# FFN, output and down tiles of a two-layer decoder step: five weight loads per 128 rows in place of six

## The chip, the cores and the metric

One core of a Trainium2 chip runs the whole program. The metric is the device time of one execution in microseconds (us). Engines: TensorE (PE; its weight loads are PEld in the profile), VectorE (DVE), ScalarE (ACT), GpSimd (POOL) and SyncE (SP), which issues most DMAs. Each runs its own list of instructions in order; semaphores join them.

## What is computed

One inference step of a decoder trunk of two layers, on 520 tokens: 512 of a prompt and 8 single tokens of other sequences. Width is 1024, the FFN's is 2816. The change lies in the output projection and the FFN of each layer:

```python
mix = jnp.concatenate([a, m], axis=-1) @ p['w_out']        # 1024 x 1024
x = x + rms_norm(mix, p['g_post_mix'])
h2 = rms_norm(x, p['g_pre_ffn'])
g = h2 @ w_gate                                            # 1024 x 2816
c = conv_b + sum(ext[:, j:j + T] * conv_w[j] for j in range(3))   # ext: two earlier rows, then g
f = (gelu(c) * (h2 @ w_val)) @ w_down                      # 2816 x 1024
x = x + rms_norm(f, p['g_post_ffn'])
```

All inputs and outputs are float32.

## The kernel before

Activations lie transposed: partitions are features, in tiles of 128, and the free dimension is the 520 tokens (`TOK`), cut in two halves of 260 (`HT`), since a PSUM bank holds 512 float32 values. `KD` is 8 (1024 / 128), `NF` is 22 (2816 / 128).

Accuracy near float32 comes from three products of rounded operands. A weight tile W and an activation tile X are each split into an upper part (ScalarE copies it into a rounded float32 type, `upper...`) and a lower part (VectorE subtracts the upper part from the value, `lower...`). For each 128 rows k, `product_in_parts` (L875) adds upper W x upper X, upper W x lower X and lower W x upper X to PSUM, each for both halves: six matmuls of 260 columns, and each loads its 128 x 128 weights again. The two halves of one output tile lie in two neighbouring banks, at columns 0 to 259 of each.

Per layer the stages after attention are:

- Output stage: `mixed_out` makes 8 tiles of 8 steps each. The first 6 are whole; the last 2 are made in halves, so that the norm of the first half can start early. `output_tile` (ScalarE) copies a tile from PSUM to `mo` and writes its squares; VectorE adds up the squares (`add_tile_squares`). TensorE may reuse the banks of a tile when `evac` says that its squares are written.
- FFN loop: `gate_or_value` makes gate tile i, then value tile i, for i = 0 to 21. Tiles 0 and 1 are made in halves while the norms end. `gate_and_value` (L1262) waits ahead of gate tile i for `gate_ev` and ahead of value tile i for `val_used` with count i, which says that value tile i - 1 is consumed. On VectorE `conv_tile` (L2225) multiplies the gate tile by the norm out of PSUM (L2244), makes the convolution (L2248 to L2255), prepares the lower part of the next weights (L2150), multiplies the GELU by the norm (L2261) and by the value tile out of PSUM (L2266, `val_used`). On ScalarE `gate_tile` applies the GELU (L1698) and `upper_weights` makes upper parts of the next weights (L1329 is the shared copy). The weights arrive by DMA in the two slots of `W`, each after the tile that last used the slot.
- Down stage: `down` makes 8 tiles of 22 steps, the first 6 whole, over the upper parts `YH` and lower parts (`lower_y`, L2168) of the 22 FFN tiles y. The first down weights are loaded when value tile 20 is done (L646), made into upper parts by `upper_down_part` (ScalarE) and into lower parts by `lower_down_part` (L2157, VectorE). In down tile 0, step k waits for the lower part of y's tile k, and steps 0, 8 and 16 for parts 0, 1 and 2 of its weights. Four pairs of banks are used in turn.

The orders are written out by hand. At the end of the FFN, ScalarE's is, before:

```python
                upper_weights(NF - 1, NF // 2 - 1, 1, 1)
                gate_tile(NF - 2, 0, False)
                upper_y(range(3, 6))
                upper_down_part(0, 0)
                gate_tile(NF - 1, 1, False)
                upper_down_part(0, 1)
                upper_down_part(0, 2)
                act.wait_ge(*val_used(l, NF))
```

and VectorE's: `conv_tile(NF - 2)`, `lower_y(range(6))`, `conv_tile(NF - 1)` with `lower_down_part(0, 0)` in its middle, `lower_down_part(0, 1)`, `lower_down_part(0, 2)`, `lower_y(range(6, NF))`.

Of the kernel before, what the change touches and what calls it, by code (L numbers as in the profile page):

```python
# [24 lines left out]
P = 128  # L25
# [15 lines left out]
HT = TOK // 2  # L41
NT = SEQ // P
# [118 lines left out]
def build(nc, A, O, scratch, pages):  # L161
# [28 lines left out]
    with ctx:  # L190
# [6 lines left out]
        def rounded(name, shape):  # L197

            return nc.alloc_sbuf_tensor_at(name + "_r", shape, F32R, offset=place[name])

        C = sb("C", [P, NCONST])

        def const(name, rows=P):
# [53 lines left out]
        flat = {n: rounded(n, [P, size]) for n, size in  # L257
                (("W", 2 * NF * P), ("hT", KD * TOK), ("moR", KD * TOK), ("yR", NF * TOK), ("QZC", 4 * TOK),
                 ("SQ", 4 * TOK), ("XPb", 4 * (POOL_BUF + SEQ)), ("QQ", 8 * TOK), ("SEL", 3 * KEYS_ALL),
                 ("NAT", 5 * KVW), ("kid", 10 * HD), ("kT", TOK), ("kiT", TOK))}  # L260
# [82 lines left out]
        ps = ctx.enter_context(nc.psum_tensor("ps", [P, 8, 512], F32))  # L343

# [145 lines left out]
        upd = Signal("upd", 4 * KD)  # L490
        gate_ev = Signal("gate_ev", NF)
# [330 lines left out]
        def _(pe):  # L822
# [52 lines left out]
            def product_in_parts(banks, hi, lo, xhi, xlo, nk, before=None, fs=(0, 1), signal=tile_done):  # L875

                for k in range(nk):
                    if before:
                        before(k)
                    for n, (w, x) in enumerate(((hi, xhi), (hi, xlo), (lo, xhi))):  # L880
                        for f in fs:
                            last = mm(ps[:, banks[f], 0:HT], w(k), half(x(k), f),  # L882
                                      start=(k == 0 and n == 0), stop=(k == nk - 1 and n == 2))
                if signal:
                    last.then_inc(signal.sem, 1)

            def layer(l):
# [296 lines left out]
                def mixed_out(m, fs=(0, 1), before=None, signal=tile_done):  # L1184
                    slot, u = m // 2 % 2, m % 2

                    def part(k):
                        at = 256 * MIX_ORDER[k] + P * u
                        return slice(at, at + P)
                    product_in_parts((2 * u, 2 * u + 1), lambda k: OH[slot][:, part(k)],  # L1190
                                     lambda k: lower_w(slot, part(k).start, part(k).stop),
                                     lambda k: MH[MIX_ORDER[k]], lambda k: tile_of("hT", MIX_ORDER[k]), KD,
                                     before, fs, signal)
# [20 lines left out]
                def gate_or_value(i, u, a, fs=(0, 1), before=None, signal=tile_done, banks=None):  # L1214

                    product_in_parts(banks or gate_banks(0)[a], lambda k: WH[u][:, 1024 * a + P * k:1024 * a + P * (k + 1)],
                                     lambda k: lower_w(u, 1024 * a + P * k, 1024 * a + P * (k + 1)),
                                     lambda k: tile_of("moR", k), lambda k: tile_of("hT", k), KD, before, fs, signal)
# [58 lines left out]
                def down(m, fs=(0, 1), hook=None, signal=tile_done):  # L1277
# [13 lines left out]
                    product_in_parts(down_banks(m), upper, lambda k: lower_w(m % 2, k * P, (k + 1) * P),  # L1291
                                     lambda k: YH[k], lambda k: tile_of("yR", k), NF, there, fs, signal)
# [31 lines left out]
        def _(act):  # L1324
# [53 lines left out]
            def output_tile(l, n, g, k, banks):  # L1378

                act.wait_ge(*tile_done(l, g + 1))  # L1380
                square_free(l, n, 0, k)
                copy(halves(mo[:, k, :]), both(banks))
                nc.scalar.activation(halves(squares_at(n, k)), both(banks), ACT.Square).then_inc(evac.sem, 1)
# [14 lines left out]
            def layer(l):  # L1398
# [295 lines left out]
                def gate_tile(i, u, first):  # L1694
                    act.wait_ge(*conv_done(l, i + 1))
                    if not first:
                        act.wait_ge(*val_used(l, i - 1))
                    nc.scalar.activation(GE[:, u, :], CV[:, u, :], ACT.Gelu_apprx_tanh).then_inc(gelu_done.sem, 1)  # L1698

# [44 lines left out]
        def _(dve):  # L1744
# [25 lines left out]


# [25 lines left out]
            def layer(l):  # L1797
# [427 lines left out]
                def conv_tile(i, u, rnd, first, split_next=True, between=None):  # L2225
# [18 lines left out]
                    tt(halves(G[:, u, 2:522]), both(banks[0]), halves(rstd[:, :]), ALU.mult).then_inc(gate_ev.sem, 1)  # L2244
# [13 lines left out]
                    elif between:  # L2258
# [7 lines left out]
                    tt(y.rearrange("p a (f t) -> p (a f) t", f=2), halves(GE[:, u, :]), both(banks[1]), ALU.mult  # L2266
                       ).then_inc(val_used.sem, 1)
# [110 lines left out]
```

## Time and profile before

| | |
|---|---|
| device time, median of 3 executions | 1479.5 us (1473.54 to 1493.01) |
| profiled execution, span from the first to the last instruction | 1476.0 us |
| its own time | the page gives none beside the span |
| TensorE busy | 1374.7 us, 93% |
| VectorE, ScalarE, GpSimd busy | 55%, 33%, 13% |
| mean granted TensorE clock | 0.970 of 2.4 GHz |

Times inside the program are us from the span's start. Layer 0 has its output stage from 293 to 340, its FFN from 343 to 609 and its down stage from 609 to about 721; layer 1 repeats it some 727 us later. "Busy" of TensorE is from a matmul's start to its modelled end, so neighbouring matmuls overlap: the time that one takes is the distance of two starts. In a timeline, a row of several instructions runs from the first one's start to the last one's end. Square brackets hold the idle time of the engine just before the row, and what ended it.

### The profile page before, as it was taken

Reading aid. Unit: us, or ns where it says so; the run is one execution under the profiler, and the core shown is the slowest. Engines: PE = TensorE matmul, PEld = TensorE weight load, DVE = VectorE, ACT = ScalarE, POOL = GpSimd, SP = SyncE. Lnnn points to the kernel's source line nnn. Section 1 sums busy time; section 2 is a strip of 40 time slices with the busy share of each in tenths; the row PEclk is TensorE's granted clock in tenths of the full one; section 3 lists DMA queues with packets and bytes.
Section 4 is the critical chain, followed back from the end, with each engine's and each line's share of the span. In section 5 each row is a group of like instructions: output and inputs, shape, how many; then the busy total and the mean of one; then the engine's idle time right before and its main releaser. Section 6 shows DMA issues by size and latency. Waiting matters only on the chain.

```text
span 1476.0 us, 26124 instructions
## 1 busy us (share of the span) xinstructions
PE 1374.7 (93%) x9828; PEld 1215.5 (82%) x9828; DVE 815.4 (55%) x1836; ACT 489.0 (33%) x971; POOL 192.5 (13%) x238
## 2 busy tenths in 40 slices
PE   6899978997999999999997989789989999999997
PEld 4765754697999999999976547458989999999997
DVE  2447777437655665822353587764377556566223
ACT  5222136545322222522342221564442222225221
POOL 1000454005000000000020005620140000000001
PEclk9999978999999999999998999699999999999999
DMA  8970112021323222232269401010213222222231
GB/s 313 229 131 0 36 40 87 1 86 41 104 86 98 86 88 97 85 113 79 80 246 162 95 9 67 23 65 5 95 60 100 86 93 92 86 94 95 89 112 59
DMA packets 51940, 133.28 MB, mean 90 GB/s; under 512 B 6559, under 2 KB 29951, under 8 KB 44783
## 3 DMA queue, kind: packets, MB, share of 16 engines
q1 hardware_dynamic: 49039, 119.52, 28.1%
q0 software_dynamic: 2816, 12.62, 2.6%
q8 instruction: 54, 0.88, 0.3%
q14 instruction: 31, 0.25, 0.1%
HBM read 119.94 MB, written 12.82 MB: 90 GB/s over the span
## 4 chain that ended last, share of the span: by engine, by line
PE 73%; DVE 12%; issue 4%; DMA 3%; ACT 2%; SPq 1%; POOL 1%; DVEq 0%; POOLq 0%; ACTq 0%
PE ps L882 57%; PE ps L869 2%; PE ps L986 2%; PE ps L1167 2%; PE ps L1048 2%; PE ps L1146 1%; DVE SEL L1887 1%; DVE moR L1782 1%; DMA W<-in_w_pairs 1%; DVE yR L1956 1%; PE ps L1039 1%; DMA moR<-in_idx_pages,part_of 1%; DVE SEL L1918 1%; DVE W_r L2150 1%; PE ps L1156 1%
## 5 line engine op out<-in xcount | busy, mean ns | idle before, releaser
L882 PE MATMUL ps<-moR_r,W_r 128*128 128x260 f32 x1376 | 285.5, 283 | 0.0
L882 PEld LDWEIGHTS ps<-moR_r,W_r 128*128 128x128 f32 x1376 | 215.1, 189 | 0.0
L882 PE MATMUL ps<-hT_r,QZC_r 128*128 128x260 f32 x864 | 178.3, 283 | 0.0
L882 PE MATMUL ps<-moR_r,SQ_r 128*128 128x260 f32 x704 | 147.6, 284 | 2.4 <-DVE W_r L2150 2.4
L882 PE MATMUL ps<-hT_r,SQ_r 128*128 128x260 f32 x704 | 146.0, 282 | 0.0
L882 PE MATMUL ps<-moR_r,QZC_r 128*128 128x260 f32 x672 | 139.5, 284 | 1.0 <-DVE hT_r L2172 0.8
L882 PEld LDWEIGHTS ps<-hT_r,QZC_r 128*128 128x128 f32 x864 | 135.1, 189 | 0.0
L882 PEld LDWEIGHTS ps<-moR_r,SQ_r 128*128 128x128 f32 x704 | 110.8, 189 | 2.8 <-DVE W_r L2150 2.8
L882 PEld LDWEIGHTS ps<-hT_r,SQ_r 128*128 128x128 f32 x704 | 110.5, 188 | 0.0
L2244 DVE TENSOR_TENSOR SEL<-ps,rstd 128x520 f32<-128x520 f32 x44 | 30.8, 699 | 141.6 <-PE ps L882 137.6
L882 PEld LDWEIGHTS ps<-moR_r,QZC_r 128*128 128x128 f32 x672 | 105.3, 189 | 2.3 <-DVE hT_r L2172 2.3
L1329 ACT ACTIVATE QZC_r<-W 128x1024 fp32r<-128x1024 f32 (+1 forms) x64 | 70.2, 1106 | 106.5 <-DMA W<-in_w_vals 63.5
L714 POOL TENSOR_TENSOR xT<-xT,moR 128x260 f32<-128x260 f32 x48 | 43.7, 928 | 464.2 <-DVE moR L1782 464.0
L1698 ACT ACTIVATE SEL<-SEL 128x520 f32<-128x520 f32 x44 | 28.2, 640 | 208.5 <-DVE SEL L2255 208.5
L1329 ACT ACTIVATE SQ_r<-W 128x1024 fp32r<-128x1024 f32 x54 | 56.4, 1051 | 81.8 <-DMA W<-in_w_vals 65.2
L882 PE MATMUL ps<-yR_r,QZC_r 128*128 128x260 f32 x384 | 82.8, 284 | 0.0
L809 POOL COPY QQ<-SEL 128x10 f32 x44 | 9.8, 223 | 471.5 <-DVE SEL L2244 471.5
L882 PE MATMUL ps<-SEL_r,W_r 128*128 128x260 f32 x312 | 67.0, 284 | 0.0
L882 PEld LDWEIGHTS ps<-yR_r,QZC_r 128*128 128x128 f32 x384 | 61.3, 188 | 0.3 <-issue 0.3
L869 PE MATMUL ps<-hT,W 128*128 128x260 f32 x256 | 59.3, 386 | 0.0
L1880 DVE MAX8 M<-SEL 128x8 f32<-128x256 f32 (+2 forms) x96 | 53.6, 559 | 9.9 <-DVE SEL L1887 0.3
L2150 DVE TENSOR_TENSOR W_r<-W,QZC_r 128x1024 fp32r<-128x1024 f32 x44 | 55.5, 1262 | 4.6 <-ACT QZC_r L1329 4.6
(366 smaller groups left out, 3058.7 us busy)
## 6 DMA issues: line engine op xcount, KB each, us to landing
W<-in_w_gates SPq DMA_DIRECT2D x44, 512.0 KB, 3.4
W<-in_w_vals SPq DMA_DIRECT2D x44, 512.0 KB, 3.4
W<-in_w_downs SPq DMA_DIRECT2D x16, 1024.0 KB, 5.0
W<-in_w_pairs SPq DMA_DIRECT2D x12, 1024.0 KB, 9.9
pages_by_slot<-moR SPq DMA_DIRECT2D x8, 1024.0 KB, 5.4
yR<-pages_by_slot SPq DMA_DIRECT2D x16, 512.0 KB, 18.6
W<-in_w_outs SPq DMA_DIRECT2D x8, 1024.0 KB, 4.9
W<-in_w_downs SPq DMA_DIRECT2D x16, 384.0 KB, 5.7
```

The lines of the kernel that those rows point to most:

```text
L714: nc.gpsimd.tensor_tensor(half(xT[:, k, :], f), half(xT[:, k, :], f), half(mo[:, k, :], f), ALU.add).then_inc(x_ready.sem, 1)
L869: last = mm(ps[:, 2 * (g % 2) + f, 0:HT], lhsT(k), rhs[:, k, f * HT:(f + 1) * HT], start=(k == 0), stop=(k == nk - 1))
L882: last = mm(ps[:, banks[f], 0:HT], w(k), half(x(k), f), start=(k == 0 and n == 0), stop=(k == nk - 1 and n == 2))
L986: last = mm(ps[:, 6 + a, :], qM[:, P * b:P * b + P], IK[:, b, 4 * a:4 * a + 4, :].rearrange("p j r -> p (j r)"), start=(b == 0), stop=(b = ...
L1039: mm(ps[:, 4 + d % 2, 0:P * (t + 1)], qiT[rows, h // 2, t * P:(t + 1) * P], kiT[rows, 0:P * (t + 1)], start=True, stop=True).then_inc(dot_ ...
L1048: last = mm(ps[:, 2 * (t % 2) + f, 0:HT], pair_w(3 + t // 2)[:, k, t % 2 * P:(t % 2 + 1) * P], hT[:, k, f * HT:(f + 1) * HT], start=(k == ...
L1167: last = mm(ps[64 * n:64 * n + 64, 6 + t % 2, j * P:(j + 1) * P], NAT[:, kt, 200 + 64 * n:264 + 64 * n], ART[:, i % 2, kt * P:(kt + 1) * P ...
L1329: return nc.scalar.activation(out, in_, ACT.Copy)
L1698: nc.scalar.activation(GE[:, u, :], CV[:, u, :], ACT.Gelu_apprx_tanh).then_inc(gelu_done.sem, 1)
L1880: st.add(nc.vector.max(M8[:, t - 1, :], left))
L2150: tt(lower_w(u, at.start, at.stop), W[:, u, at], WH[u][:, at], ALU.subtract).then_inc(wlo_ready.sem, 1)
L2244: tt(halves(G[:, u, 2:522]), both(banks[0]), halves(rstd[:, :]), ALU.mult).then_inc(gate_ev.sem, 1)
```

## The change

The 520 tokens are cut at 282 (`CUT`) instead of 260; 238 remain (`REST`). Per 128 rows a whole tile now takes five matmuls: upper x upper, upper x lower and lower x upper for the first 282 tokens, into the last 282 columns of the first bank; one with upper weights over an operand of 2 x 238 columns, the upper and the lower activations of the last 238 tokens, into columns 0 to 475 of the second bank; and one with lower weights over 238 columns, added to the first 238 of these. The products of upper weights and lower activations thus stand apart (columns 238 to 475), and VectorE adds them after ScalarE has copied the tile's 520 neighbouring columns out of PSUM. Tiles made in halves, and the indexer's products, stay as they are. New semaphores: `mo_copied`, `mo_whole`, `gate_copied`, `gate_whole`, `value_copied`, `value_whole`.

ScalarE's new copies in the FFN stand in `gate_tile` and `value_tile`; where these stand in its order is in the diff. (The operand of two runs is one access pattern over all activation buffers, `parts`, in place of separate ones.)

```diff
+CUT = 282
+REST = TOK - CUT
+        def upper_and_lower(hi, lo):
+            late = hi[:, CUT:TOK]
+            return bass.AP(tensor=late.tensor, offset=late.offset,
+                           ap=[list(late.ap[0]), [lo.offset - hi.offset, 2], [1, REST]])
+        def joined(bank):
+            return ps_flat[:, 512 * (bank + 1) - CUT:512 * (bank + 1) - CUT + TOK]
+        def added(bank):
+            return ps[:, bank + 1, REST:2 * REST]
 ...
+                    if paired:
+                        H, L = xhi(k), xlo(k)
+                        first, rest = ps[:, banks[0], 512 - CUT:512], ps[:, banks[0] + 1, 0:2 * REST]
+                        mm(first, hi(k), H[:, 0:CUT], start=(k == 0), stop=False)
+                        mm(first, hi(k), L[:, 0:CUT], start=False, stop=False)
+                        mm(first, lo(k), H[:, 0:CUT], start=False, stop=(k == nk - 1))
+                        mm(rest, hi(k), upper_and_lower(H, L), start=(k == 0), stop=False, skip_group_check=True)
+                        last = mm(rest[:, 0:REST], lo(k), H[:, CUT:TOK], start=False, stop=(k == nk - 1),
+                                  skip_group_check=True)
+                        continue
 ...
@@ output_tile (ScalarE)
-                copy(halves(mo[:, k, :]), both(banks))
-                nc.scalar.activation(halves(squares_at(n, k)), both(banks), ACT.Square).then_inc(evac.sem, 1)
+                copy(mo[:, k, :], joined(banks[0])).then_inc(mo_copied.sem, 1)
+                act.wait_ge(*mo_whole(l, (KD - 2) * (n // 2) + k + 1))
+                nc.scalar.activation(squares_at(n, k), mo[:, k, :], ACT.Square).then_inc(evac.sem, 1)
@@ gate_tile and the order at the end of the FFN (ScalarE)
                 def gate_tile(i, u, first):
+                    if not first:
+                        act.wait_ge(*tile_done(l, i * 2 + (GV_T + 1)))
+                        act.wait_ge(*conv_done(l, i - 1))
+                        act.wait_ge(*co_ev(l, i - 1))
+                        copy(G[:, u, 2:522], joined(gate_banks(0)[0][0])).then_inc(gate_copied.sem, 1)
                     act.wait_ge(*conv_done(l, i + 1))
 ...
+                def value_tile(i):
+                    act.wait_ge(*tile_done(l, i * 2 + (GV_T + 2)))
+                    y = yT[:, i:i + 1, :] if isinstance(i, int) else yT[:, bass.ds(i, 1), :]
+                    copy(y.rearrange("p a t -> p (a t)"), joined(gate_banks(0)[1][0])).then_inc(value_copied.sem, 1)
 ...
                         gate_tile(r * 2 + u, u, False)
+                        value_tile(r * 2 + u)
                 upper_weights(NF - 1, NF // 2 - 1, 1, 0)
                 upper_y(range(0, 3))
                 upper_weights(NF - 1, NF // 2 - 1, 1, 1)
                 gate_tile(NF - 2, 0, False)
                 upper_y(range(3, 6))
                 upper_down_part(0, 0)
+                value_tile(NF - 2)
                 gate_tile(NF - 1, 1, False)
                 upper_down_part(0, 1)
                 upper_down_part(0, 2)
+                value_tile(NF - 1)
@@ VectorE
+            def add_lower_part(l, n, k, banks):
+                dve.wait_ge(*mo_copied(l, (KD - 2) * (n // 2) + k + 1))
+                m = mo[:, k, CUT:TOK]
+                tt(m, m, added(banks[0]), ALU.add).then_inc(mo_whole.sem, 1)
 ...
+                add_lower_part(l, 1, 0, gate_banks(0)[0])
                 for k in range(1, KD - 2):
                     if k in (2, 4):
                         lower_out(k // 2 + 1)
+                    add_lower_part(l, 1, k, gate_banks(0)[k % 2])
                     add_tile_squares(l, 1, k, evac(l, WO_T + k + 1))
 ...
@@ conv_tile (VectorE), the value tile likewise
+                        dve.wait_ge(*gate_copied(l, i - 1))
+                        late = G[:, u, 2 + CUT:522]
+                        tt(late, late, added(banks[0][0]), ALU.add).then_inc(gate_whole.sem, 1)
+                        dve.wait_ge(*gate_whole(l, i - 1))
+                        tt(G[:, u, 2:522], G[:, u, 2:522], rstd[:, :], ALU.mult).then_inc(gate_ev.sem, 1)
 ...
                 lower_down(1)
+                add_lower_part(l, 3, 0, down_banks(0))
                 for k in range(1, KD - 2):
                     lower_down(k + 1)
+                    add_lower_part(l, 3, k, down_banks(k))
                     add_tile_squares(l, 3, k, evac(l, EVAC_DN + k + 1))
```

## Rows read from the trace of the kernel before

**Rows 1.** The page: busy time, and the chain that ended last by line.
```profile
PE 1374.7 (93%) x9828; PEld 1215.5 (82%) x9828; DVE 815.4 (55%) x1836; ACT 489.0 (33%) x971; POOL 192.5 (13%) x238
...
PE ps L882 57%; PE ps L869 2%; PE ps L986 2%; PE ps L1167 2%; PE ps L1048 2%; PE ps L1146 1%; DVE SEL L1887 1%; DVE moR L1782 1%; DMA W<-in_w_pairs 1%; DVE yR L1956 1%; PE ps L1039 1%; DMA moR<-in_idx_pages,part_of 1%; DVE SEL L1918 1%; DVE W_r L2150 1%; PE ps L1156 1%
```
**Rows 2.** Busy time by stretch: FFN loop, down, output, start of FFN.
```profile
402.00:590.00 188.00, 188.00 (x1570) 188.00 (x1569) 109.10 (x163) 44.39 (x52) 3.08 (x16) 1.00 0.29 92
606.00:704.00 98.00, 98.00 (x821) 98.00 (x820) 37.28 (x47) 33.01 (x50) 0.00 (x0) 1.00 0.25 89
293.00:328.00 35.00, 35.00 (x293) 35.00 (x294) 12.04 (x11) 14.36 (x21) 0.00 (x0) 1.00 0.18 62
342.80:346.10 3.30, 2.93 (x12) 2.67 (x12) 3.30 (x8) 0.79 (x2) 2.50 (x3) 0.50 0.59 238
```
(Columns: stretch, its length, busy time and count of PE, PEld, DVE, ACT, POOL; granted clock; DMA share; GB/s.)

**Rows 3.** Timeline of TensorE around 343 us, first FFN matmuls.
```profile
343.17 0.56 PE L1235 MATMUL ps<-moR_r,QZC_r 128*128 128x260 f32 x1 [2.60 <-DVE hT_r L2172]
343.52 0.42 PE L1235 MATMUL ps<-hT_r,QZC_r 128*128 128x260 f32 x1
...
345.48 0.42 PE L1235 MATMUL ps<-hT_r,QZC_r 128*128 128x260 f32 x1
```
(Columns: start, time to the last one's end, engine, line, operation, out<-in, weights, operand, count.)

**Rows 4.** Timelines of plain float32 matmuls (PE) and loads (PEld).
```profile
102.00 4.46 PE L986 MATMUL ps<-yR 128*128 128x512 f32 x10
...
159.79 3.45 PE L869 MATMUL ps<-hT,W 128*128 128x260 f32 x15
...
334.29 0.74 PEld L848 LDWEIGHTS ps<-C,TS 128*128 128x128 f32 x6
```
**Rows 5.** Timeline, output stage: ScalarE's copy of a tile, VectorE's 260-column sum.
```profile
304.65 0.60 ACT L1329 ACTIVATE moR<-ps 128x520 f32<-128x520 f32 x1 [4.64 <-PE ps L882]
...
330.93 0.43 DVE L1760 TENSOR_TENSOR TS<-TS,SQ 128x260 f32<-128x260 f32 x1 [1.46 <-ACT SQ L1393]
```
**Rows 6.** Timeline of VectorE: one turn of the FFN loop, and the output stage.
```profile
311.42 2.29 DVE L2118 TENSOR_TENSOR W_r<-W,QZC_r 128x2048 fp32r<-128x2048 f32 x1 [4.94 <-ACT QZC_r L1329]
...
501.24 0.55 DVE L2248 TENSOR_SCALAR SEL<-SEL,V 128x512 f32<-128x512 f32 x1 [0.37 <-DVE SEL L2244]
...
506.60 1.22 DVE L2150 TENSOR_TENSOR W_r<-W,QZC_r 128x1024 fp32r<-128x1024 f32 x1
511.76 0.70 DVE L2244 TENSOR_TENSOR SEL<-ps,rstd 128x520 f32<-128x520 f32 x1 [3.94 <-PE ps L882]
```
**Rows 7.** Timeline of TensorE: starts of gate 21, value 21, down tile 0.
```profile
597.64 0.40 PE L882 MATMUL ps<-moR_r,SQ_r 128*128 128x260 f32 x2
...
603.38 0.40 PE L882 MATMUL ps<-moR_r,SQ_r 128*128 128x260 f32 x2
...
609.12 0.41 PE L882 MATMUL ps<-NAT_r,QZC_r 128*128 128x260 f32 x2
```
**Rows 8.** Timeline of ScalarE at the end of layer 0's FFN.
```profile
603.21 1.06 ACT L1329 ACTIVATE QZC_r<-W 128x1024 fp32r<-128x1024 f32 x1 [5.68 <-DMA W<-in_w_downs]
...
608.31 0.83 ACT L1329 ACTIVATE QQ_r<-W 128x768 fp32r<-128x768 f32 x1
```
**Rows 9.** Timeline of VectorE at the end of layer 0's FFN.
```profile
598.52 1.91 DVE L2168 TENSOR_TENSOR yR_r<-yR,NAT_r 128x520 fp32r<-128x520 f32 x3
...
603.58 0.70 DVE L2244 TENSOR_TENSOR SEL<-ps,rstd 128x520 f32<-128x520 f32 x1 [1.31 <-PE ps L882]
...
606.70 1.22 DVE L2157 TENSOR_TENSOR W_r<-W,QZC_r 128x1024 fp32r<-128x1024 f32 x1
...
610.00 1.22 DVE L2157 TENSOR_TENSOR W_r<-W,QZC_r 128x1024 fp32r<-128x1024 f32 x1
...
612.01 3.75 DVE L2168 TENSOR_TENSOR yR_r<-yR,SEL_r 128x520 fp32r<-128x520 f32 x6
```
**Rows 10.** Timeline of ScalarE at the end of layer 1's FFN.
```profile
1329.82 1.06 ACT L1329 ACTIVATE QZC_r<-W 128x1024 fp32r<-128x1024 f32 x1 [5.38 <-DMA W<-in_w_downs]
```

More of the change, by code:

```diff
@@ L195, in sb @@
             return ctx.enter_context(nc.sbuf_tensor(name, shape, dt))
-        def rounded(name, shape):
-            return nc.alloc_sbuf_tensor_at(name + "_r", shape, F32R, offset=place[name])
         C = sb("C", [P, NCONST])
@@ L254, in build @@
         CVO = QQ[:, 0:10 * NF].rearrange("p (i n) -> p i n", i=NF)
-        flat = {n: rounded(n, [P, size]) for n, size in
-                (("W", 2 * NF * P), ("hT", KD * TOK), ("moR", KD * TOK), ("yR", NF * TOK), ("QZC", 4 * TOK),
+        sizes = (("W", 2 * NF * P), ("hT", KD * TOK), ("moR", KD * TOK), ("yR", NF * TOK), ("QZC", 4 * TOK),
                  ("SQ", 4 * TOK), ("XPb", 4 * (POOL_BUF + SEQ)), ("QQ", 8 * TOK), ("SEL", 3 * KEYS_ALL),
-                 ("NAT", 5 * KVW), ("kid", 10 * HD), ("kT", TOK), ("kiT", TOK))}
+                 ("NAT", 5 * KVW), ("kid", 10 * HD), ("kT", TOK), ("kiT", TOK))
+        starts = {n: (place[n] - place["hT"]) // 4 for n, _ in sizes}
+        parts = nc.alloc_sbuf_tensor_at("parts_r", [P, max(starts[n] + size for n, size in sizes)], F32R,
+                                        offset=place["hT"])
+        flat = {n: parts[:, starts[n]:starts[n] + size] for n, size in sizes}
         def tile_of(name, a):
@@ L343, in build @@
         ps = ctx.enter_context(nc.psum_tensor("ps", [P, 8, 512], F32))
+        ps_flat = ps[:, :, :].rearrange("p b t -> p (b t)")
+        def upper_and_lower(hi, lo):
[6 more added lines that the diff above has]
+            return ps[:, bank + 1, REST:2 * REST]
         def main(g):
@@ L490, in build @@
         upd = Signal("upd", 4 * KD)
+        mo_copied = Signal("mo_copied", 2 * (KD - 2))
+        mo_whole = Signal("mo_whole", 2 * (KD - 2))
+        gate_copied = Signal("gate_copied", NF - 2)
+        gate_whole = Signal("gate_whole", NF - 2)
+        value_copied = Signal("value_copied", NF - 2)
+        value_whole = Signal("value_whole", NF - 2)
         gate_ev = Signal("gate_ev", NF)
@@ L873, in product, with product_in_parts @@
                 last.then_inc(tile_done.sem, 1)
-            def product_in_parts(banks, hi, lo, xhi, xlo, nk, before=None, fs=(0, 1), signal=tile_done):
+            def product_in_parts(banks, hi, lo, xhi, xlo, nk, before=None, fs=(0, 1), signal=tile_done, paired=False):
                 for k in range(nk):
@@ L1192, in mixed_out @@
                                      lambda k: MH[MIX_ORDER[k]], lambda k: tile_of("hT", MIX_ORDER[k]), KD,
-                                     before, fs, signal)
+                                     before, fs, signal, len(fs) == 2)
                 for m in range(KD - 2):
@@ L1217, in gate_or_value @@
                                      lambda k: lower_w(u, 1024 * a + P * k, 1024 * a + P * (k + 1)),
-                                     lambda k: tile_of("moR", k), lambda k: tile_of("hT", k), KD, before, fs, signal)
+                                     lambda k: tile_of("moR", k), lambda k: tile_of("hT", k), KD, before, fs, signal,
+                                     len(fs) == 2)
                 pe.wait_ge(*evac(l, GV_T))
@@ L1291, in down @@
                     product_in_parts(down_banks(m), upper, lambda k: lower_w(m % 2, k * P, (k + 1) * P),
-                                     lambda k: YH[k], lambda k: tile_of("yR", k), NF, there, fs, signal)
+                                     lambda k: YH[k], lambda k: tile_of("yR", k), NF, there, fs, signal, len(fs) == 2)
                 def down_bank_free(m):
@@ L2243, in conv_tile @@
                         dve.wait_ge(*co_ev(l, i - 1))
-                    tt(halves(G[:, u, 2:522]), both(banks[0]), halves(rstd[:, :]), ALU.mult).then_inc(gate_ev.sem, 1)
+                    if first:
+                        tt(halves(G[:, u, 2:522]), both(banks[0]), halves(rstd[:, :]), ALU.mult).then_inc(gate_ev.sem, 1)
+                    else:
+                        dve.wait_ge(*gate_copied(l, i - 1))
[3 more added lines that the diff above has]
+                        tt(G[:, u, 2:522], G[:, u, 2:522], rstd[:, :], ALU.mult).then_inc(gate_ev.sem, 1)
                     dve.wait_ge(*gate_ev(l, i + 1))
@@ L2265, in conv_tile @@
                     y = yT[:, i:i + 1, :] if isinstance(i, int) else yT[:, bass.ds(i, 1), :]
-                    tt(y.rearrange("p a (f t) -> p (a f) t", f=2), halves(GE[:, u, :]), both(banks[1]), ALU.mult
-                       ).then_inc(val_used.sem, 1)
+                    if first:
+                        tt(y.rearrange("p a (f t) -> p (a f) t", f=2), halves(GE[:, u, :]), both(banks[1]), ALU.mult
+                           ).then_inc(val_used.sem, 1)
+                    else:
+                        dve.wait_ge(*value_copied(l, i - 1))
+                        y = y.rearrange("p a t -> p (a t)")
+                        late = y[:, CUT:TOK]
+                        tt(late, late, added(banks[1][0]), ALU.add).then_inc(value_whole.sem, 1)
+                        dve.wait_ge(*value_whole(l, i - 1))
+                        tt(y, y, GE[:, u, :], ALU.mult).then_inc(val_used.sem, 1)
                 conv_tile(0, 0, l * (NF // 2), True, False)
```

## The prediction, made before the changed kernel was timed

> **What bounds the kernel now.** I read the page's shares and its chain first: TensorE is busy 93% of the span, and its instructions of line 882, the three-part products, are 57% of the chain that ended last [rows 1]. Then the table by stretch: in the FFN loop, the down stage and the output stage TensorE is busy the whole time at the full clock, with the other engines far below [rows 2]. There a change of TensorE's time per tile is a change of the total, as long as nothing else becomes late. In the loop 1570 matmuls take 188.0 us, 119.7 ns each; the down stage gives 98.0 / 821 = 119.4 [rows 2].
>
> A 260-column operand at 2.4 GHz, one column a cycle, needs 108.3 ns. So 11.4 ns of each interval are something else, and the change is worth what these are. Three readings. At half clock the same matmuls follow each other every (345.48 - 343.52) / 9 = 217.8 ns [rows 3], and 260 columns at 1.2 GHz are 216.7: the excess is 1.1 ns. Plain float32 matmuls stand in the trace as two records per call, each with one weight load and two passes over the columns. One record of 512 columns takes (4.46 - 0.59) / 9 = 430 ns, one of 260 columns (3.45 - 0.38) / 14 = 219 ns, that is two passes plus 2 to 3 ns; and six loads of 128 columns with one-column matmuls behind them take (0.74 - 0.19) / 5 = 110 ns each [rows 4]. So a load is of the same length as 260 columns, and where the columns last clearly longer than a load the excess is 2 to 3 ns. I read 119.7 as the time of a weight load beside a running matmul: line 882 is now bound by loads, by a little.
>
> **The change, per 128 rows.** Before: 6 x 119.7 = 718. After: three matmuls of 282 columns (117.5 ns, with 2.3 of excess 119.8, level with the load: I take 121 since two nearly equal times seldom meet exactly), one of 476 (198.3 + 2.3 = 201), one of 238 (99.2, so the load's 120). Sum 3 x 121 + 201 + 120 = 684, a gain of 34. Best case: a load costs only the 110 of [rows 4], so 3 x 119.8 + 201 + 110 = 670, a gain of 48. Worst case with the same columns: every load adds its 11.4, so 1560 x 0.4167 + 5 x 11.4 = 707, a gain of 11. The trace has no matmul of this kind with another width and none whose operand is two runs; I price the second run at nothing and name it below. I take 34, since both the half clock and the float32 records show a maximum, not a sum.
>
> The count: per layer 6 output tiles of 8 steps, 20 FFN tiles of 2 x 8 (tiles 0 and 1 stay in halves), 6 down tiles of 22: 48 + 320 + 132 = 500, both layers 1000. Gain **34 us**.
>
> **What is added beside it.** In the FFN loop ScalarE copies each gate and value product (0.60 us [rows 5]); VectorE adds 238 columns (0.43, by its 260-column sum [rows 5]) and waits for its own result (0.37 in the loop [rows 6]), and the multiply stays. On VectorE: 2 x (0.43 + 0.37), and 0.6 of copy ahead of the gate's add, 2.2 us, and 16 x 0.034 = 0.5 less room because a tile pair gets shorter. Its idle time ahead of the next gate tile is 3.94 [rows 6], so about 1.2 remain. The value's copy ends beside the GELU's multiply. The bank of a product is needed one product (5.5 us) later. Hidden. If that cover went, each microsecond would cost 40 us (40 tiles in both layers).
>
> Output stage: tile 2's add stands behind the 2.29 us of lower parts that start at 311.42 [rows 6]: 313.7 + 0.43, Square 0.60, so the bank is free at 314.8, or 10.3 after tile 1's end, some 0.15 ahead of its copy at 304.65 [rows 5]; TensorE asks for it two tiles of 5.48 after that end, 10.96. Hidden with 0.7. Down tiles last 15 us and have four pairs of banks. Hidden. Six half tiles' endings are untouched.
>
> **Where it is not hidden: the end of the FFN.** ScalarE's new order is: upper part 0 of the first down weights, *then* the copy of value tile 20, then the copy of gate tile 21. The first needs a DMA that is issued only when value tile 20 is done. Let V be that moment (597.64 before: [rows 7]). ScalarE starts on the down weights at 603.21, V + 5.6, released by the DMA [rows 8]; next 1.0, copy 0.6, VectorE's add 0.43 and multiply 0.70 with short waits: `val_used` at V + 8.4. TensorE is through gate tile 21 at V + 5.5 (8 x 0.684) and waits for that count ahead of value tile 21: **2.9 us idle**, and value tile 21 ends at V + 13.9.
> VectorE, late too, next makes six lower parts of y, (603.58 - 598.52) less its wait of 1.31 = 3.7 [rows 9]: V + 12.1; then gate tile 21's add, 12.55; from the multiply to the down weights' lower part it is 606.70 - 603.58 = 3.1, and that is 1.2: V + 16.9. Down tile 0 waits for it from 13.9: **3.0 us idle**, start at V + 17.0 instead of V + 11.0.
> Then step 6 of down tile 0 needs y's seventh lower part. ScalarE does two more uppers before it copies value tile 21: by before they end 609.1 - 603.58 = 5.5 after the gate's multiply, V + 18.1 [rows 8, 9]; copy 18.7, add and multiply 19.9, two lower parts 2.0 (610.00 to 612.01 [rows 9]), the seventh part 0.7: V + 22.6. TensorE is there at 17.0 + 6 x 0.684 = 21.1: **1.5 us idle**. After that VectorE needs 0.61 a step and keeps ahead. In the kernel before, none of these waits exists: down tile 0 follows at 609.12 at once [rows 7].
> Together 7.5 us a layer; layer 1 has the same DMA wait (1329.82 [rows 10]): **15 us**. And an idle stretch can cost clock: after 2.60 us idle [rows 3] 342.8 to 346.1 ran at half clock [rows 2], some 12 matmuls 98 ns longer, 1.2 us. Two such stretches a layer; I count half of them, 2 us.
>
> **Sum.** The profiled execution has a span of 1476.0, and the page gives no other time for it; that is 3.5 under the median of 1479.5. 1476.0 - 34 + 15 + 2 = 1459, and on the median 1462.5: 1.1% faster. A measurement of this kernel tells about 2%, 30 us, from no change.
>
> **Rivals.**
> *The excess belongs to the columns.* Loads are hidden today and 260 columns simply take 119.7 ns. Then 1560 columns cost the same in five matmuls as in six, nothing is gained, and the waits stay: 1479.5 + 17 = 1496.5, slower than before by 1.1%. If the excess is per load (gain 11) it is 1485. The point where it decides: under 17 ns gained per 128 rows the kernel gets slower. For it speaks that load (110) and columns plus 2.3 (110.6) both lie under 119.7; against it the half clock, where 239 would be expected and 217.8 stands, and 219 for two float32 passes.
> The Trainium skill, "TensorE: Matmul & The Clock Gate", sections "Back-to-back issue gap" and "LDWEIGHTS (loading the stationary operand)", speaks for this rival: a gap is N / 2.4 + 2.5 ns, and a load of 128 columns 107 ns hidden behind it. By that rule the six matmuls take 6 x 110.8 = 665 and the five 3 x 120.0 + 200.8 + 107 = 668, so the change could only lose. The trace's 119.7 beside its 110.8 disagrees with it here.
> *The waits at the end of the FFN don't come*, since something there is shorter than I think. All of the gain arrives: 1479.5 - 34 = 1445.5, over 2% faster. Against it stands the order of ScalarE's list.
> *VectorE binds the loop.* If each add with its wait takes twice its 0.80, the 1.2 us of room become -0.4: 40 x 0.4 = 16 us, 1478.
> *Another rate for the odd shapes.* Were the 238-column matmul, or the one of two runs, done like plain float32 in four passes, it would cost 4 x 99.2 + 5 = 402 instead of 120: 282 x 1000 = 282 us, 1744. At 47 ns more per 128 rows the kernel is 2% slower. Nothing in the trace excludes it; that 260-column matmuls take the same from any tile and bank speaks weakly against it.
>
> **Chances.** My forecast 0.62; the excess belongs to columns or to each load 0.16; no waits 0.09; VectorE 0.07; another rate 0.06. The forecast's own range is 1479.5 - 48 + 17 = 1448.5 to 1470. The range for 8 in 10 takes the rivals of small gain in part: 1448 to 1488. Faster by over 2% needs 1450: no waits, and the edge of the best case, 0.13. Slower by over 2%: 0.07. The rest 0.80.
>
> **What would show it.** Right: in the FFN loop TensorE busy throughout with a gate-and-value pair every 10.9 to 11.0 us instead of 11.5, down tiles of 15.0 instead of 15.8; the 282- and 238-column matmuls at 119 to 122 ns, the 476 ones at 201; ScalarE idle 5.6 us on the down weights' DMA ahead of the copy of value tile 20; TensorE idle about 2.9, 3.0 and 1.5 us at the end of each FFN, released by VectorE. Wrong: 282 columns at 129 (excess per load), a 476-column matmul much over 205 (two runs cost), idle TensorE within the loop, or a down tile 0 that starts at once.

## The result, and the profile after

The changed kernel takes 1496.3 us (median of 20), the kernel before, beside it on the same chip, 1481.8 (median of 20): ratio 1.0113, 95% interval 1.0092 to 1.0135. It is slower by about 15 to 17 us. The prediction had 1.1% faster; the time lies where the rival "the excess belongs to the columns" put it (1496.5). The span of the profiled execution is 1495.5 us, 19.5 more than before.

The page of the changed kernel: busy time, the chain that ended last, and the costliest groups, which answer to [rows 1] (L908 to L912 are the five matmuls, L1365 is ScalarE's copy, L2308 VectorE's add of a gate tile):

```profile
PE 1386.4 (93%) x8828; PEld 1196.8 (80%) x8828; DVE 857.7 (57%) x1940; ACT 539.6 (36%) x1051; POOL 191.3 (13%) x238
...
PE ps L911 14%; PE ps L908 9%; PE ps L910 8%; PE ps L909 8%; PE ps L917 7%; PE ps L912 7%; DMA W<-in_w_pairs 3%; PE ps L894 2%; DMA moR<-in_idx_pages,part_of 2%; PE ps L1021 2%; SPq L618 2%; PE ps L1083 2%; PE ps L1202 2%; PE ps L1181 1%; DVE SEL L1944 1%
...
L911 PE MATMUL ps<-parts_r 128*128 128x476 f32 x1000 | 383.0, 383 | 0.0
L908 PE MATMUL ps<-parts_r 128*128 128x282 f32 x1000 | 295.5, 295 | 8.5 <-DVE yR L2341 4.3
```

There are 1000 fewer matmuls and loads, as counted (9828 to 8828), and 8.5 us of idle time ahead of L908 that were not there: 4.5 in layer 0 (below), 4.0 in layer 1. Now the same two stretches of the FFN loop and the down stage in both kernels (length, busy time and count of TensorE, clock, DMA share, GB/s). Before:

```profile
440.00:590.00 150.00, 150.00 (x1253) 1.00 0.29 91
640.00:700.00 60.00, 60.00 (x503) 1.00 0.28 97
```

After:

```profile
440.00:590.00 150.00, 150.00 (x1040) 1.00 0.27 91
640.00:700.00 60.00, 60.00 (x416) 1.00 0.26 93
```

Six matmuls took 6 x 150 / 1253 = 718 ns; five take 5 x 150 / 1040 = 721. The expected 684 is nowhere: a sixth of the instructions went, and the time per 128 rows rose by 3 ns. A timeline of TensorE in the changed kernel shows where the time is:

```profile
500.59 0.29 PE L908 MATMUL ps<-parts_r 128*128 128x282 f32 x1
500.72 0.29 PE L909 MATMUL ps<-parts_r 128*128 128x282 f32 x1
500.85 0.30 PE L910 MATMUL ps<-parts_r 128*128 128x282 f32 x1
500.98 0.38 PE L911 MATMUL ps<-parts_r 128*128 128x476 f32 x1
501.20 0.27 PE L912 MATMUL ps<-parts_r 128*128 128x238 f32 x1
501.31 0.30 PE L908 MATMUL ps<-parts_r 128*128 128x282 f32 x1
```

282 columns last 130 ns, 476 last 220, 238 last 110 (medians over the trace: 130.5, 220, 110). Divided by the columns these are 0.463, 0.462 and 0.462 ns; 260 columns at 119.7 were 0.460.

The end of layer 0's FFN, timeline of ScalarE, then of VectorE, then of TensorE (these answer to [rows 7 to 9]):

```profile
602.65 1.06 ACT L1365 ACTIVATE parts_r<-W 128x1024 fp32r<-128x1024 f32 x1 [4.17 <-DMA W<-in_w_downs]
603.62 0.59 ACT L1365 ACTIVATE yR<-ps 128x520 f32<-128x520 f32 x1
604.10 0.60 ACT L1365 ACTIVATE SEL<-ps 128x520 f32<-128x520 f32 x1
```
```profile
604.34 0.40 DVE L2339 TENSOR_TENSOR yR<-yR,ps 128x238 f32<-128x238 f32 x1 [6.36 <-ACT yR L1365]
604.77 0.70 DVE L2341 TENSOR_TENSOR yR<-yR,SEL 128x520 f32<-128x520 f32 x1
605.39 3.74 DVE L2225 TENSOR_TENSOR parts_r<-yR,parts_r 128x520 fp32r<-128x520 f32 x6
...
612.60 1.22 DVE L2214 TENSOR_TENSOR parts_r<-W,parts_r 128x1024 fp32r<-128x1024 f32 x1
```
```profile
605.52 0.40 PE L908 MATMUL ps<-parts_r 128*128 128x282 f32 x1 [2.16 <-DVE yR L2341]
613.87 0.40 PE L908 MATMUL ps<-parts_r 128*128 128x282 f32 x1 [2.31 <-DVE parts_r L2214]
```

That is the forecast chain: the DMA, the upper part, the copy of value tile 20, VectorE blocked for 6.36 us behind it, TensorE idle ahead of value tile 21 and again ahead of down tile 0. In layer 1 the same two waits last 2.18 and 0.84 us. And the clock dropped behind it, in layer 0 from about 614.7, after the second wait, and in layer 1 from about 1345.2, at the end of the first, so that value tile 21 was slower and the second wait shorter (stretches, columns as above):

```profile
614.70:618.00 3.30, 3.30 (x15) 0.50 0.63 258
1345.20:1348.50 3.30, 3.27 (x13) 0.50 0.00 0
```

For the size of a whole layer's part I take the distance from the last norm ahead of the FFN loop to the first one in the down stage. These rows are the start of each, before:

```profile
373.53 0.27 PE L856 MATMUL ps<-C,rcol 128*128 128x128 f32 x1
723.30 0.27 PE L856 MATMUL ps<-C,rcol 128*128 128x128 f32 x1
```

and after:

```profile
372.34 0.27 PE L881 MATMUL ps<-C,rcol 128*128 128x128 f32 x1
730.27 0.27 PE L881 MATMUL ps<-C,rcol 128*128 128x128 f32 x1
```

349.8 us became 357.9 in layer 0; in layer 1 it went from 349.8 to 357.7. Of layer 0's 8.2 us, 2.16 + 2.31 are the idle stretches, some 1.7 the half clock (3.4 us at half speed) and 452 steps x 2.9 ns = 1.3 the matmuls; the last 0.7 is not traced. The other 3.4 us of the span's 19.5 are 4.6 more ahead of layer 1's FFN loop, in its attention stage (305.8 us between two norms, 303.4 before) and in norms at half clock, less 1.2 ahead of layer 0's; these stretches differ between executions too (e2_six).

### The profile page after: what moved, and what is told of

Read it like the earlier page. It is cut to its first block, busy times and chain, and to the rows that moved or that the text cites. A ratio compares the mean times of both kernels' runs of the same rounds, so it can differ in the third digit from the quotient of the medians.

```text
span 1495.5 us, 24748 instructions
## 1 busy us (share of the span) xinstructions
PE 1386.4 (93%) x8828; PEld 1196.8 (80%) x8828; DVE 857.7 (57%) x1940; ACT 539.6 (36%) x1051; POOL 191.3 (13%) x238
## 4 chain that ended last, share of the span: by engine, by line
PE 70%; DVE 14%; DMA 7%; issue 4%; SPq 2%; ACT 2%; POOL 1%; DVEq 0%; POOLq 0%; ACTq 0%
PE ps L911 14%; PE ps L908 9%; PE ps L910 8%; PE ps L909 8%; PE ps L917 7%; PE ps L912 7%; DMA W<-in_w_pairs 3%; PE ps L894 2%; DMA moR<-in_idx_pages,part_of 2%; PE ps L1021 2%; SPq L618 2%; PE ps L1083 2%; PE ps L1202 2%; PE ps L1181 1%; DVE SEL L1944 1%
## 5 line engine op out<-in xcount | busy, mean ns | idle before, releaser
L911 PE MATMUL ps<-parts_r 128*128 128x476 f32 x1000 | 383.0, 383 | 0.0
L908 PE MATMUL ps<-parts_r 128*128 128x282 f32 x1000 | 295.5, 295 | 8.5 <-DVE yR L2341 4.3
L910 PE MATMUL ps<-parts_r 128*128 128x282 f32 x1000 | 294.6, 295 | 0.0
L909 PE MATMUL ps<-parts_r 128*128 128x282 f32 x1000 | 293.7, 294 | 0.0
L912 PE MATMUL ps<-parts_r 128*128 128x238 f32 x1000 | 273.3, 273 | 0.0
L908 PEld LDWEIGHTS ps<-parts_r 128*128 128x128 f32 x1000 | 188.5, 188 | 39.5 <-DVE yR L2341 4.9
L1365 ACT ACTIVATE parts_r<-W 128x1024 fp32r<-128x1024 f32 (+4 forms) x162 | 163.2, 1031 | 147.0 <-DMA W<-in_w_vals 65.1
L917 PE MATMUL ps<-parts_r 128*128 128x260 f32 x1488 | 192.5, 289 | 5.3 <-DVE parts_r L1876 3.2
L917 PEld LDWEIGHTS ps<-parts_r 128*128 128x128 f32 x1488 | 185.5, 193 | 8.7 <-issue 4.5
L912 PEld LDWEIGHTS ps<-parts_r 128*128 128x128 f32 x1000 | 191.2, 191 | 0.0
L910 PEld LDWEIGHTS ps<-parts_r 128*128 128x128 f32 x1000 | 190.6, 191 | 0.0
L909 PEld LDWEIGHTS ps<-parts_r 128*128 128x128 f32 x1000 | 190.5, 190 | 0.0
L911 PEld LDWEIGHTS ps<-parts_r 128*128 128x128 f32 x1000 | 190.3, 190 | 0.0
L2207 DVE TENSOR_TENSOR parts_r<-W,parts_r 128x1024 fp32r<-128x1024 f32 x88 | 111.0, 1263 | 5.2 <-ACT parts_r L1365 5.2
L2214 DVE TENSOR_TENSOR parts_r<-W,parts_r 128x1024 fp32r<-128x1024 f32 (+3 forms) x56 | 52.4, 991 | 48.8 <-ACT parts_r L1365 48.8
L2308 DVE TENSOR_TENSOR SEL<-SEL,ps 128x238 f32<-128x238 f32 x40 | 16.1, 402 | 89.6 <-ACT SEL L1365 89.6
L1827 DVE TENSOR_TENSOR moR<-moR,ps 128x238 f32<-128x238 f32 x24 | 9.6, 401 | 86.2 <-ACT moR L1365 86.2
```

What stands on the lines that cost most here:

```text
L908: mm(first, hi(k), H[:, 0:CUT], start=(k == 0), stop=False)
L909: mm(first, hi(k), L[:, 0:CUT], start=False, stop=False)
L910: mm(first, lo(k), H[:, 0:CUT], start=False, stop=(k == nk - 1))
L911: mm(rest, hi(k), upper_and_lower(H, L), start=(k == 0), stop=False, skip_group_check=True)
L912: last = mm(rest[:, 0:REST], lo(k), H[:, CUT:TOK], start=False, stop=(k == nk - 1), skip_group_check=True)
L917: last = mm(ps[:, banks[f], 0:HT], w(k), half(x(k), f), start=(k == 0 and n == 0), stop=(k == nk - 1 and n == 2))
```

## The experiments

All kernels but two are the changed kernel with an edit; ratios are against the kernel before, on the same chip. "FFN part" is the distance just defined, for layers 0 and 1.

**Two questions.** My theory was the *load*: a matmul can't be shorter than a weight load of 120 ns. Against it stood, after the result, *columns* (0.46 ns each) and *run* (108 ns at 2.4 GHz plus 11.4 for every run of columns, which fits 110 and 220 as well). The other question was whether the idle stretches come from the one line in ScalarE's order.

### e1_order

```diff
+                value_tile(NF - 2)
                 upper_down_part(0, 0)
-                value_tile(NF - 2)
```

> The changed kernel with one line moved: ScalarE copies value tile 20 out of PSUM ahead of the upper part of the first down weights, not behind it. If the two idle stretches of TensorE at the end of each FFN (2.16 and 2.31 us in layer 0 of the changed kernel, released by VectorE) come from the wait for the down weights' DMA in ScalarE's list, both go, in both layers, with the half clock behind them: 9 us and 1 to 3 us of clock, so about 1484 to 1487 on the scale of 1496.3. Time per 128 rows stays at 720 ns under every theory. If they come from VectorE being too slow in general, they stay and the time is 1494 to 1497.

1488.4 us, a little above the expected 1484 to 1487; ratio 1.0067 (1.0042 to 1.0092). FFN part 353.0 and 353.0, from 357.9 and 357.7. ScalarE there:

```profile
602.40 0.58 ACT L1365 ACTIVATE yR<-ps 128x520 f32<-128x520 f32 x1
606.80 1.06 ACT L1365 ACTIVATE parts_r<-W 128x1024 fp32r<-128x1024 f32 x1 [3.81 <-DMA W<-in_w_downs]
607.77 0.59 ACT L1365 ACTIVATE SEL<-ps 128x520 f32<-128x520 f32 x1
```

What TensorE waited for from 580 to 640 in it (total, times, longest):

```profile
PE ps L908 <- DVE parts_r L2225: 1.0, 1, 1.0
PE ps L908 <- DVE parts_r L2214: 0.2, 1, 0.2
```

The copy no longer waits for the DMA, both stretches of over 2 us are gone, and the clock stays full. So one line of order cost 4.9 + 4.7 = 9.6 us of FFN part, with its clock; the two ratios, each with an interval of 3 to 4 us either side, give 7. What is left is the wait for y's seventh lower part (L2225), one of 1.0 us in each layer, and with it 3.2 us a layer above the kernel before.

### e2_six

```diff
-                        mm(rest, hi(k), upper_and_lower(H, L), start=(k == 0), stop=False, skip_group_check=True)
+                        mm(rest[:, 0:REST], hi(k), H[:, CUT:TOK], start=(k == 0), stop=False, skip_group_check=True)
+                        mm(rest[:, REST:2 * REST], hi(k), L[:, CUT:TOK], start=(k == 0), stop=(k == nk - 1),
+                           skip_group_check=True)
```

> The changed kernel with the 476-column matmul done as two of 238 columns, each with its own weight load: six loads per 128 rows again, the same 1560 columns, everything else as in the changed kernel. Theory columns (a single-pass matmul takes 0.4625 ns per column, loads are hidden): 3 x 131 + 3 x 110 = 723 ns per 128 rows, time as the changed kernel, 1496 within 3. Theory run (each run of columns costs 11.4 ns beside 2.4 GHz): 3 x 129 + 3 x 110.6 = 719, 1492 to 1496. My theory before the result, the load (a matmul can't be shorter than a load of 120): 3 x 131 + 3 x 120 = 753, 30 us slower than the changed kernel.

It sets a second start flag in one bank; by my reading this drops the first product of the last 238 tokens, so this kernel leaves out upper x upper of the first 128 rows there. The widths and loads are as meant. 1505.7 us (median of 5), ratio 1.0174 (1.0125 to 1.0224), some 9 us above the changed kernel. The profiled execution is the longest of the five, 1523.7, with a slow attention stage of layer 1 (320.0 us between the norms around it; 305.8 in the changed kernel), so from its trace I read the matmuls only. Medians in their order: 134, 131, 130 for 282 columns, then 113, 111, 111 for 238, 730 ns together. The 753 of the load theory are excluded. But 8 to 9 ns above the changed kernel's 722 are more than columns or run alone give; over 1000 steps they are the 9 us of the ratio. Some 4 of them come with splitting the fourth matmul in two (113 + 111 in place of 220): e7_six264 pays as much for it where every matmul outlasts a load. The other 4 fit a load of about 112 ns that three short matmuls in a row no longer quite cover.

### e4_cut320

```diff
-CUT = 282
+CUT = 320
```

> The changed kernel with the tokens cut at 320 instead of 282: three matmuls of 320 columns, one of 2 x 200, one of 200. Theory columns: 148, 185 and 92.5, or for the last the length of a weight load, 110 to 112: 3 x 148 + 185 + 111 = 740 per 128 rows, 17 to 20 us slower than the changed kernel, 1513 to 1516. Theory run: 144.7, 189.5 and 94.7 or the load's 111: 3 x 144.7 + 189.5 + 111 = 735. The widths tell them apart: 148 against 144.7, and 185 against 189.5.

1508.7 us, ratio 1.0185 (1.0135 to 1.0235); 1513 to 1516 were expected, from 740 ns per 128 rows. Timeline of TensorE:

```profile
500.43 0.33 PE L908 MATMUL ps<-parts_r 128*128 128x320 f32 x1
500.60 0.31 PE L909 MATMUL ps<-parts_r 128*128 128x320 f32 x1
500.75 0.31 PE L910 MATMUL ps<-parts_r 128*128 128x320 f32 x1
500.89 0.35 PE L911 MATMUL ps<-parts_r 128*128 128x400 f32 x1
501.08 0.25 PE L912 MATMUL ps<-parts_r 128*128 128x200 f32 x1
```

Medians 168, 146, 147, 182, 92, together 735. The 147 for 320 lie between the values of columns (148) and run (144.7) and don't decide; the 182 for 2 x 200 are near columns' 185 and exclude run's 189.5. The 200 columns last 92, less than any load seen here; the next matmul then lasts 168 in place of 147. 92 + 168 = 147 + 113: the load acts as a floor of about 113 ns that shows one matmul late. So both theories held a piece: about 0.46 ns per column, and a load of 112 to 113, which 260 columns cover with 7 ns to spare, 282 with 17, and 238 don't quite.

### e5_one_run

```diff
-                        mm(rest, hi(k), upper_and_lower(H, L), start=(k == 0), stop=False, skip_group_check=True)
+                        mm(rest, hi(k), H[:, TOK - 2 * REST:TOK], start=(k == 0), stop=False, skip_group_check=True)
```

> The changed kernel with the two-run operand of 2 x 238 columns replaced by one run of 476 columns of the upper part, so this kernel leaves out the product of upper weights and lower activations for the last 238 tokens and adds another in its place. Theory columns: the 476-column matmul stays at 220 ns. Theory run: it falls to 198.3 + 11.4 = 210 ns, and the time by 10 us. If the second run alone cost the difference to my forecast of 201, it falls to 201.

One execution, 1489.0 us. Timeline:

```profile
500.52 0.37 PE L911 MATMUL ps<-parts_r 128*128 128x476 f32 x1
500.73 0.27 PE L912 MATMUL ps<-parts_r 128*128 128x238 f32 x1
```

The 476 columns of one run last 217 ns (median; 0.456 a column) against 220 of two runs. The second run costs 3 ns here; the run theory, with 210, is out, and so is my 201. It is no price of a second run as such: 2 x 200 columns in e4_cut320 (0.456 a column) and 2 x 256 in e8_five264 (0.454) cost no more than one run.

### e6_order2

```diff
-                lower_down_part(0, 1)
-                lower_down_part(0, 2)
-                lower_y(range(6, NF))
+                lower_y(range(6, 8))
+                lower_down_part(0, 1)
+                lower_y(range(8, 14))
+                lower_down_part(0, 2)
+                lower_y(range(14, NF))
```

(on top of e1_order's)

> The kernel with value tile 20's copy ahead of the down weights, and beside that VectorE makes y's lower parts 6 and 7 before the second part of the down weights, and 8 to 13 before the third. That kernel still shows 1.23 us between two matmuls at step 6 of down tile 0 in each layer. If that wait stands behind the two weight parts in VectorE's list, it goes: FFN and down stage of a layer fall from 353.0 to about 351.9 us (349.8 in the kernel before), the time by 2 us. If it comes from the copy, add and multiply of value tile 21 alone, at least half of it stays.

Ratio 1.0042 (0.9999 to 1.0085); FFN part 352.7 and 352.8. The wait is mostly still there:

```profile
PE ps L908 <- DVE parts_r L2225: 0.7, 1, 0.7
```

But it is another wait. Timeline of VectorE, then of TensorE:

```profile
614.06 1.31 DVE L2225 TENSOR_TENSOR parts_r<-yR,parts_r 128x520 fp32r<-128x520 f32 x2 [0.71 <-ACT parts_r L1365]
615.29 1.22 DVE L2214 TENSOR_TENSOR parts_r<-W,parts_r 128x1024 fp32r<-128x1024 f32 x1
616.43 3.74 DVE L2225 TENSOR_TENSOR parts_r<-yR,parts_r 128x520 fp32r<-128x520 f32 x6
```
```profile
610.43 0.40 PE L908 MATMUL ps<-parts_r 128*128 128x282 f32 x1
...
617.27 0.37 PE L908 MATMUL ps<-parts_r 128*128 128x282 f32 x1 [0.73 <-DVE parts_r L2225]
```

Down tile 0 starts at 610.43, and at 617.27 stands its step 8. The wait at step 6 is gone: the seventh lower part is ready at about 614.76, when TensorE comes to it. Step 8 now waits for the ninth, which the edit put behind the 1.22 us of the weights' second part. So neither forecast came out: the order of the list did make the wait at step 6, and the new order makes nearly as long a one at step 8, in both layers. VectorE is idle for 1.23 us ahead of the add of value tile 21, waiting for ScalarE's copy, and again for 0.71 at 614.06. The weights' second part could be made there; that was not run.

### e7_six264 and e8_five264

Both reorderings and a cut at 264, so that every matmul lasts longer than a load. e8_five264 has five loads; e7_six264 has e2_six's edit with `start=False` on the second, six loads.

```diff
-CUT = 282
+CUT = 264
```

> Both reorderings, a cut at 264 tokens, and the operand of two runs done as two matmuls of 256 columns with a load each: six loads per 128 rows and 1560 columns, with the copies and adds of the changed kernel. Theory columns (0.46 ns each, a load of 112 hidden under 118): 718 to 720 ns per 128 rows, the same time as its partner with five loads and the same cut, within 2 us. Theory load, as in my prediction: 719 here and 118 + 3 x 120 + 216 = 694 in its partner. Against the kernel before it shows what the copies and adds alone cost: 2 to 6 us if only waits at the stage's end are left.

> Both reorderings, a cut at 264 tokens, five loads per 128 rows: 264, 264, 264, 2 x 256 and 256 columns. Theory columns: 121.5 x 3 + 236 + 118 = 719 ns, plus 3 for the second run, the same as its partner with six loads, within 3 us. If a load cost anything here it would be faster than its partner by that: 11 ns a load would be 11 us.

e7_six264: ratio 1.0028 (0.9998 to 1.0058), FFN part 351.4 and 351.5. e8_five264: ratio 1.0013 (0.9984 to 1.0042), FFN part 349.3 and 349.5. The two stretches, first with six loads, then with five:

```profile
440.00:590.00 150.00, 150.00 (x1252) 1.00 0.28 91
640.00:700.00 60.00, 60.00 (x504) 1.00 0.28 97
```
```profile
440.00:590.00 150.00, 150.00 (x1051) 1.00 0.28 94
640.00:700.00 60.00, 60.00 (x422) 1.00 0.27 97
```

6 x 150 / 1252 = 719 against 5 x 150 / 1051 = 714 ns in the loop, 714 against 711 in the down stage. Here one load and one matmul less is worth 3 to 5 ns per 128 rows, 4 us in the whole kernel, not the 34 of my sum; the trace shows it, the ratios' intervals are wider than it.

The mean distances of two starts at full clock say where these 3 to 5 ns are: 118.1 ns for 256 columns, 119.9 for 260, 121.6 for 264, 146.6 for 320, 182.5 for 2 x 200, 216.4 for 476 in one run and 232.5 for 2 x 256. All lie within 0.2 ns of 3.7 + 0.447 per column (an estimate, drawn through these seven). So a quotient of 0.46 is a fixed part of about 3.7 ns and 0.447 a column, and a matmul saved saves the fixed part. Whether that belongs to the matmul or to its load no run tells, since each removed both.

The same five loads cut at 282 take 721, 7 ns more, 3.4 us a layer (352.7 less 349.3). The short matmul is not it: 238 columns take 110, as the line has it. The 2 x 238 take 220 (line: 216.5), and the three of 282 on average 131 (line: 129.8). Why this cut lies off the line stays open. 282 is the only cut here that is not a multiple of four (260, 264 and 320 are); no experiment varied this alone. Six loads with the new copies and adds stand 1.6 us a layer above the kernel before: that is what the way out of PSUM costs once the order is mended. e8_five264 and the kernel before can't be told apart; a wait of 0.75 us a layer is left in it, at step 8 of down tile 0 as in e6_order2.

### e9_zero_y

The kernel before, in one execution:

```diff
-                    fs.add(tt(GE[:, u, :], GE[:, u, :], rstd[:, :], ALU.mult))
+                    if l == 1:
+                        fs.add(ts(GE[:, u, :], GE[:, u, :], 0.0, None, ALU.mult))
+                    else:
+                        fs.add(tt(GE[:, u, :], GE[:, u, :], rstd[:, :], ALU.mult))
```

> The kernel before, but in layer 1 the GELU's result is multiplied by zero, so this kernel leaves out the FFN of layer 1: all operands of its down stage are zeros (weights not). Layer 0 stays as it is, and is the measure in the same trace. If the 0.46 ns per column come from the current that the data draws, layer 1's down matmuls of 260 columns fall from 120 to 111 ns, and the stage by 132 x 2 x 3 x 9 ns = 7 us. If they come from the kind of matmul (how float32 operands are read in a single pass), they stay at 120.

Down stages of layers 0 and 1, in the columns as above:

```profile
625.00:700.00 75.00, 75.00 (x629) 1.00 0.27 97
1350.00:1425.00 75.00, 75.00 (x629) 1.00 0.23 79
```

With activations or zeros as the moving operand, the pace is the same to one matmul in 629. It is not the data of that operand; the weights were the same.

### e10_bf16_high

The kernel before, in one execution; `narrow` is set in layer 1's down stage:

```diff
+                            if narrow:
+                                W1, X1 = W1.bitcast(BF16)[:, 1:2 * P:2], X1.bitcast(BF16)[:, 1:2 * HT:2]
```

> The kernel before, but in layer 1's down stage both operands are read as bfloat16, the upper two bytes of each float32 value in place (so this kernel leaves out the lower bits there). Addresses, columns, loads and order stay; layer 0 is the measure in the same trace. If the 0.46 ns per column belong to single-pass float32 operands, the 260-column matmuls of layer 1's down stage fall to 108.3 + 2.5 = 111 ns and the stage's 792 matmuls of whole tiles by 7 us. If every matmul of one pass has it, they stay at 120.

```profile
625.00:700.00 75.00, 75.00 (x629) 1.00 0.27 97
1350.00:1420.00 70.00, 70.00 (x606) 1.00 0.29 104
```

120 ns fell to 116 (0.446 a column), not to 111: a third of the excess of 11.4 over 108.3 went with the float32 operands, the rest stayed. These bfloat16 values are read at every second place; what they would take side by side is not shown. And the kernel gained nothing: its FFN part is 349.6 in both layers. TensorE came early to the halves of down tile 6 and waited for VectorE; then the clock was halved (0.42 us in the last row, 0.28 before):

```profile
1437.36 0.28 PE L885 MATMUL ps<-NAT_r,XPb_r 128*128 128x260 bf16 x1 [1.99 <-DVE W_r L2160]
...
1438.40 0.42 PE L885 MATMUL ps<-kid_r,XPb_r 128*128 128x260 bf16 x1
```

## Why the prediction was wrong, point by point

**What bounds.** Right: TensorE, all through the FFN and down stages. The loop stayed covered, with more room than the 1.2 us I left, since a tile pair did not get shorter: VectorE stood ready 2.55 us ahead of a gate tile's add, of which the copy took 0.6. VectorE there:

```profile
511.69 0.40 DVE L2308 TENSOR_TENSOR SEL<-SEL,ps 128x238 f32<-128x238 f32 x1 [2.55 <-ACT SEL L1365]
```

**The step that failed** is "I read 119.7 as the time of a weight load beside a running matmul: line 882 is now bound by loads". The load is 110 to 113, near what [rows 4] said; the 119.7 are 260 columns, hidden loads and all. I had two pieces of evidence for a maximum of columns and load, the 217.8 at half clock and the 219 of two float32 passes [rows 3, 4]. Both hold in the traces after too, but neither speaks for the load: at half clock a column takes 0.83 ns, and what makes it 0.46 in place of 0.417 at full clock doesn't show; and the float32 records are another kind of matmul. I transferred a rate between kinds and called the remainder a load. The row that would have warned was in the same group: 110 ns per load is under 119.7, and so is 110.6 for the columns, and I took the number that neither gave for the one that suited the sum. The term "gain 34" was in truth -3 with this cut, and +3 to +5 with a better one (e8_five264): a matmul saved together with its load gives back only the fixed 3.7 ns.

**The waits at the end of the FFN** were right in place and releaser: 2.9 and 3.0 us forecast, 2.16 and 2.31 measured in layer 0, 2.18 and 0.84 in layer 1. The first is shorter since gate tile 21 took 8 x 0.721 instead of 8 x 0.684 (0.3 us) and the down weights came some 0.4 us sooner after value tile 20 (about 5.2 instead of 5.6). The third (1.5) came out as 1.0 in layer 1, and in layer 0 it was lost in the half clock. With the clock I counted 17 us; the idle stretches over both layers are 8.5 and the two stretches at half clock cost 3.4, some 12 together. e1_order took back 9.6 of FFN part. Sized too high, right in kind.

**The rival** "the excess belongs to the columns" is what happened: no gain, the waits stay, 1479.5 + 17 = 1496.5. That it hit 1496.3 is partly luck: its 17 us of waits were too many by some 5, and the 3 us of slower matmuls at this cut, slower stretches elsewhere and a kernel before that itself took 1481.8 in place of 1479.5 made up for them. The break-even of 17 ns gained per 128 rows was too high for the same reason; with 12 us of waits it is 12 ns. The rule that I weighed there, of the Trainium skill's "TensorE: Matmul & The Clock Gate", section "Back-to-back issue gap" (N / 2.4 + 2.5 ns, which the section gives for a matmul by itself), was right in that nothing is gained; its gaps of 120 for 282 columns and 201 for 476 disagree with the measured 130.5 and 220. I gave this rival 0.16 with the per-load case; the argument against it, "where 239 would be expected", took for granted that an excess scales with the clock.

**The other rate for odd shapes** did not come: 238 columns last 110 ns, 200 last 92, and a second run costs 3 ns or nothing.

## What to carry to other kernels

Before removing weight loads, divide the time of one matmul by its columns at two widths that both last longer than a load: if the quotient is nearly the same, the loads are already hidden and columns count, beside a small fixed part that the difference of the two times gives. An interval that neither the load nor the columns explain is an open number, not a price. And when an evacuation gains a step on a second engine, look at what each in-order list holds ahead of that step at the end of a loop, where the next stage's first transfer stands: one line there cost 9.6 of the 16.1 us that the two FFN parts grew by. After reordering such a list, look at which step the next wait stands: a wait of much the same length need not be the same one (e6_order2).

## What the runs showed of the hardware

- A single-pass float32 matmul at the full clock takes 0.454 to 0.463 ns per column between 200 and 512 columns (92 ns for 200, 110 for 238, 118 for 256, 120 for 260, 130.5 for 282, 147 for 320, 217 for 476, 232.5 for 2 x 256), or about 3.7 ns and 0.447 a column, and zeros as the moving operand change nothing. At half clock it is 0.84 (399 ns for 476), about one column a cycle. Operands read as bfloat16 in place: 0.446. Why it isn't 0.417 stays open.
- A weight load of 128 float32 columns takes 110 [rows 4] to 113 ns (e2_six, e4_cut320). The one matmul clearly shorter than that (200 columns, 92 ns) is not itself longer; the next one is, by 21 ns.
- TensorE's idle stretches of 1.86 us (e4_cut320, layer 1), 1.91 (e2_six, layer 1), 1.99 (e10_bf16_high), 2.07 and 2.10 (e5_one_run), 2.18 (changed kernel, layer 1; e4_cut320, layer 0), 2.31 (changed kernel, layer 0), 2.34 (e2_six, layer 0) and 2.60 [rows 3] were each followed, about at their end or up to 1.2 us later, by about 3.4 us at half clock, 1.7 us lost; those of 2.16 at 603 us in the changed kernel and 2.00 at 614 us in e4_cut320 were not. So the length alone does not decide. In e1_order, where no such stretch is left at the FFN's end, the clock stays full there.
